# Last down product by token, one key unit beside the expert items, and a shorter setup

### What is the reference?

```python
def first_block(x, ...):
    for i in range(DEPTH):
        x = x + 0.5 * swiglu(rmsnorm(x, ffn_norm[i, 0]), ffn_w_in[i, 0], ffn_w_out[i, 0])
        ...
def second_block(x, ...):
    ...
    ffn = moe_ffn(h2, ...)          # 32 experts, 4 per token
    x = x + gt2 * rms_norm(ffn, g_post_ffn[l])
def memory_cross_attention(h, mem_n, wq, wk, wv, wo):
    ...
    k = (mem_n @ wk).reshape(b, m, XA_HEADS, XA_HEAD_DIM)     # wk: 1024 x 1024
    ...
def third_block(x, mem, ...):
    ...                              # attention and state-space branches, cross attention
    f = conv_ffn(h, ffn_w_up[l], ffn_conv_w[l], ffn_conv_b[l], ffn_w_down[l])   # inner width 2816
    x = x + rms_norm_3(f, norm_ffn_post[l])
    return x
```

### What was edited?

Three independent parts.

1. Setup. Only the first 32 parameter rows (`ffn_norm`) are turned in the setup. The other rows are issued behind the first weights, turned in the first feed-forward after its first unit, and copied to `params` there. The first pair of weight units is issued ahead of the rows.
2. Key unit. The last 256 columns of the memory keys leave the branches. Their weights are loaded at the begin of the expert items, and two pieces of eight matmuls run in items 18 and 19. The branches have 16 native units in place of 17, and their last two now run behind the gate product of the scan.
3. Last down product. Token by token: the hidden parts are stationary, 512 weight columns move. The norm, the sum with the transposed residual and the store follow in the same block, four stores in place of two.

```diff
-            load_rows(sp, 0)
             first.issue(sp, 1)
+            sp.wait_ge(zeroed, 4)
+            parameters.load(sp, 0)
...
+            act.wait_ge(zeroed, 4)
+            parameters.load_first(act)
             act.dma_start(K.consts[:, P:], const[:, P:]).then_inc(consts_in, 16)
+            parameters.load(act, 1)
...
+            pe.wait_ge(parameters.first_in, 16)
+            banks.vacant(pe, first_bank)
+            nc.tensor.transpose(K.ps[0][:, 0:FIRST], parameters.raw[0][0:FIRST, :], K.ident[0:FIRST, 0:FIRST])\
+                .then_inc(banks.full[0], 1)
...
+class ParameterPart(ModulationPart):
+    def turn(self, pe):
+        K, at = self.M.K, self.turned_at
+        self.parameters.await_rows(pe)
+        K.banks.vacant(pe, at)
+        for g, rows in enumerate(self.parameters.raw):
+            m = K.nc.tensor.transpose(K.ps[at[0]][:, g * P:(g + 1) * P], rows, K.ident)
+        m.then_inc(K.banks.full[at[0]], 1)
+    def read_rows(self, act):
+        self.M.K.banks.read(act, self.turned_at)
+        super().read_rows(act)
+    def write_columns(self, dve):
+        K, at, first = self.M.K, self.turned_at, self.parameters.FIRST
+        K.banks.ready(dve, at)
+        K.nc.vector.tensor_copy(K.params[:, first:], K.ps[at[0]][:, first:]).then_inc(K.banks.free[at[0]], 1)
+        super().write_columns(dve)
...
+class KeyUnit:
+    FIRST, PIECES = 18, 2
+    def load(self, sp):
+        sp.dma_start(self.room[:, :, :], self.weights.rearrange("(t p) n -> p t n", p=P)).then_inc(self.loaded.sem, 16)
+    def tensor(self, pe, i, ps):
+        n = i - self.FIRST
+        if not 0 <= n < self.PIECES:
+            return
+        pe.wait_ge(*self.loaded(16))
+        for k in range(DT):
+            m = self.K.nc.tensor.matmul(ps[:, 0:S], self.room[:, k, n * P:(n + 1) * P], self.mem[:, k, :], start=k == 0, stop=k == DT - 1)
+        m.then_inc(self.multiplied.sem, 1)
...
             memory.load(sp)
+            keys.load(sp)
...
-    SCALAR_PIECES, VECTOR_PIECES, TENSOR_PIECES = 11, 17, 16
+    SCALAR_PIECES, VECTOR_PIECES, TENSOR_PIECES = 11, 20, 20
...
             native.multiply(pe, 4)
-            native.multiply(pe, 5)
             state_inputs(1)
             for n in range(Q):
+                native.multiply(pe, 5 + 2 * n)
                 native.multiply(pe, 6 + 2 * n)
-                native.multiply(pe, 7 + 2 * n)
                 state_outputs(n)
                 if n + 2 < Q:
                     state_inputs(n + 2)
-            native.multiply(pe, 14)
+            native.multiply(pe, 13)
...
+            native.multiply(pe, 14)
             native.multiply(pe, 15)
-            native.multiply(pe, 16)
...
+class TokenNorm(Residual):
+    def tensor(self, pe, squares):
+        K = self.K
+        for j, at in enumerate(self.turned_at):
+            K.banks.vacant(pe, at)
+            for q in range(4):
+                t, block = (4 * j + q) % DT, j // 2
+                m = K.nc.tensor.transpose(K.ps[at[0]][:, q * P:(q + 1) * P], K.x[:, t, block * P:(block + 1) * P], K.ident)
+            m.then_inc(K.banks.full[at[0]], 1)
+    def scalar(self, act, out, squares):
+        K, activation = self.K, self.K.nc.scalar.activation
+        K.asteps.eng = act
+        K.asteps.link(activation(self.sums[:, 4:5], K.col("eps"), ACT.Sqrt))
+        for block in range(TB):
+            for b in (2 * block, 2 * block + 1):
+                out.ready(act, b)
+            K.asteps.link(activation(self.junk[:, block * D:(block + 1) * D], K.banks.all[:, block * D:(block + 1) * D], ACT.Square,
+                                     accum_out=self.sums[:, block:block + 1]))
+            activation(self.sums[:, 2 + block:3 + block], self.sums[:, block:block + 1], ACT.Sqrt, bias=K.col("eps"), scale=1.0 / D)\
+                .then_inc(self.roots.sem, 1)
+    def vector(self, dve, out, squares):
+        K, v, link = self.K, self.K.nc.vector, self.K.vsteps.link
+        K.vsteps.eng = dve
+        dve.wait_ge(*self.gain_loaded(16))
+        for block in range(TB):
+            rstd = self.sums[:, 2 + block:3 + block]
+            dve.wait_ge(*self.roots(block + 1))
+            link(v.reciprocal(rstd, rstd))
+            for half in range(2):
+                b, columns = 2 * block + half, slice(half * 512, (half + 1) * 512)
+                v.scalar_tensor_tensor(self.tokens[:, block, columns], K.ps[b][:, :], rstd, self.gain[:, columns], ALU.mult, ALU.mult)\
+                    .then_inc(K.banks.free[b], 1)
+            for half in range(2):
+                b, columns, at = 2 * block + half, slice(half * 512, (half + 1) * 512), self.turned_at[2 * block + half]
+                K.banks.ready(dve, at)
+                K.banks.read(dve, out.at[b])
+                v.tensor_tensor(self.tokens[:, block, columns], self.tokens[:, block, columns], K.ps[at[0]][:, :], ALU.add)\
+                    .then_inc(K.banks.free[at[0]], 1)
...
+def down_unit_by_token(K, weights, hidden, first, full=None):
+    for b in range(4):
+        block, half = divmod(b, 2)
+        for kk in range(2):
+            m = multiply_parts(K, K.ps[b][:, :], [h[:, block * P:(block + 1) * P] for h in hidden(kk)],
+                               [w[:, kk * D + half * 512:kk * D + (half + 1) * 512] for w in weights], first and kk == 0, False,
+                               skip_group_check=True)
...
+                if finish.by_token:
+                    tile = [i * (2 * HIGHS) + (2 * u + kk) for kk in range(2)]
+                    m = down_unit_by_token(K, weights, hidden, first, full)
...
-            with pe.Fori(0, down_trips) as i:
-                for u, unit in enumerate(loop_down):
-                    down(i, peeled + u, unit, u, full=banks.full if u == HIGHS - 1 else None)
+            with nullcontext(range(down_trips)) if finish.by_token else pe.Fori(0, down_trips) as trip:
+                for i in trip if finish.by_token else (trip,):
+                    for u, unit in enumerate(loop_down):
+                        down(i, peeled + u, unit, u, full=banks.full if u == HIGHS - 1 else None)
```

More of the change, by code:

```diff
@@ L13 @@
 import math
-from contextlib import ExitStack
+from contextlib import ExitStack, nullcontext
 import numpy as np
@@ L579 @@
     room = None
+    by_token = False
     def __init__(self, K, scale=None):
@@ L705, in done, with __init__, plan, store @@
         self.K.squares_added.done(1)
+class TokenNorm(Residual):
+    by_token = True
+    def __init__(self, K, a, room, squares, gain, sums, out):
+        self.K, self.a, self.room, self.gain, self.sums, self.out = K, a, room, gain, sums, out
+        self.tokens = flat(room).rearrange("p (b d) -> p b d", b=TB)
+        self.junk = flat(squares)
+        self.gain_loaded, self.roots = K.exps, K.maxima
+        self.written = [K.nc.alloc_semaphore(f"out_written{b}") for b in range(TB)]
+    def plan(self, norm):
+        self.turned_at = [self.K.banks.take(4 + j) for j in range(4)]
+    def load(self, sp):
+        sp.dma_start(self.gain, self.a["norm_ffn_post_3"].broadcast_to([P, D])).then_inc(self.gain_loaded.sem, 16)
+    def tensor(self, pe, squares):
[35 more added lines that the diff above has]
+                    .then_inc(K.banks.free[at[0]], 1)
+    def store(self, sp):
+        K = self.K
+        for block in range(TB):
+            for half in range(2):
+                columns = slice(half * 512, (half + 1) * 512)
+                K.banks.read(sp, self.turned_at[2 * block + half])
+                sp.dma_start(self.out[0, block * P:(block + 1) * P, columns], self.tokens[:, block, columns])\
+                    .then_inc(self.written[block], 16)
+        for block in range(TB):
+            sp.wait_ge(self.written[block], 32)
+    def done(self):
+        self.gain_loaded.done(16)
+        self.roots.done(TB)
@@ L850, in down_unit_by_parts @@
                                    first and kk == 0 and c % 2 == 0, last and kk == 1, skip_group_check=True)
+        if full is not None and b < 3:
+            m.then_inc(full[b], 1)
+    return m
+def down_unit_by_token(K, weights, hidden, first, full=None):
[5 more added lines that the diff above has]
+                               skip_group_check=True)
         if full is not None and b < 3:
@@ L1454, in _ @@
                 next_weights.issue(sp)
+            if finish.by_token:
+                finish.store(sp)
         @block.tensor
@@ L1473, in down, with hidden @@
                 tile = [bass.ds(i * (2 * HIGHS) + (2 * u + kk), 1) for kk in range(2)]
-                down_unit_by_parts(K, (high_place(K, place), ring.part(unit[0])),
-                                   lambda kk: (hid_high[:, tile[kk], :], hid_low[:, tile[kk], :]),
-                                   first, False, full).then_inc(ring.used[unit[0]], 1)
+                weights = high_place(K, place), ring.part(unit[0])
+                def hidden(kk):
+                    return hid_high[:, tile[kk], :], hid_low[:, tile[kk], :]
```

(111 more changed lines are left out.)

21 lines of the change are left out of this document (14 added, 7 removed).

### Where does the old version spend its time?

How to read it: one execution, slowest core, us unless ns; L and a number is a source line. 1 busy time by engine, 2 the same in 40 slices (tenths; PEclk the granted TensorE clock), 3 DMA queues, 4 the chain that set the end, 5 groups by cost and what they waited for, 6 DMA issues and landing times. The chain is left out here.

```text
span 2755.0 us, 41209 instructions
## 1 busy us (share of the span) xinstructions
PE 2622.1 (95%) x16320; PEld 1937.6 (70%) x16321; DVE 1436.5 (52%) x1989; ACT 967.4 (35%) x1180; POOL 9.7 (0%) x16
## 2 busy tenths in 40 slices
PE   7999999999999989799999999999999899998998
PEld 6898988988988977654444444444444478787998
DVE  6845768487478647543244222222122266655884
ACT  4435546365346423411111221121112155234562
POOL 0000000000000000000000000000000000000000
PEclk9999999999999999779999999999999999999999
DMA  7665646647555531569979999999997744342452
GB/s 236 220 229 182 239 138 217 236 159 259 188 195 193 219 140 57 201 233 419 420 291 419 420 420 419 420 420 420 420 417 324 295 126 145 120 171 92 153 198 77
DMA packets 259035, 698.81 MB, mean 254 GB/s; under 512 B 18403, under 2 KB 177839, under 8 KB 209615
## 3 DMA queue, kind: packets, MB, share of 16 engines
q1 hardware_dynamic: 258452, 695.89, 66.6%
q10 hardware_dynamic: 474, 1.37, 0.2%
HBM read 696.16 MB, written 1.05 MB: 253 GB/s over the span
## 5 line engine op out<-in xcount | busy, mean ns | idle before, releaser
L868 DVE TENSOR_TENSOR weight_parts<-weight_slots,weight_parts 128x2048 fp32r<-128x2048 f32 x208 | 473.8, 2288 | 178.1 <-ACT weight_parts L862 176.3
L3335 PE MATMUL bank<-weight_slots,item_x 128*64 128x512 f32 x2176 | 497.6, 605 | 16.9 <-DMA weight_slots<-in_w_mlp 16.9
L862 ACT ACTIVATE weight_parts<-weight_slots 128x2048 fp32r<-128x2048 f32 x208 | 393.7, 1909 | 183.2 <-DMA weight_slots<-in_ffn_w_out 77.3
L1262 PE MATMUL bank<-h_parts,weight_parts 128*128 128x512 f32 x1536 | 384.5, 392 | 1.4 <-DVE u L1252 1.4
L3335 PEld LDWEIGHTS bank<-weight_slots,item_x 128*64 128x64 f32 x2176 | 152.6, 138 | 309.4 <-issue 289.3
L3512 DVE TENSOR_TENSOR expert_sum_then_keys<-bank,expert_sum_then_keys 128x512 f32<-128x512 f32 x136 | 84.4, 683 | 490.9 <-PE bank L3379 490.9
L1262 PEld LDWEIGHTS bank<-h_parts,weight_parts 128*128 128x128 f32 x1536 | 275.0, 188 | 49.6 <-issue 1.6
L880 PE MATMUL bank<-hidden_high,weight_parts 128*128 (+1 forms) x1760 | 306.0, 278 | 3.8 <-DVE weight_parts L868 3.6
L880 PEld LDWEIGHTS bank<-hidden_high,weight_parts 128*128 128x128 f32 x1760 | 267.0, 188 | 4.8 <-issue 4.8
L3366 PE MATMUL bank<-weight_slots,item_act 128*64 128x512 f32 x1088 | 244.4, 602 | 10.3 <-DVE item_act L3505 3.2
L880 PE MATMUL bank<-hidden_low,weight_parts 128*128 (+1 forms) x880 | 243.8, 277 | 0.0
(11 more groups left out here) (595 smaller groups left out, 3137.6 us busy)
## 6 DMA issues: line engine op xcount, KB each, us to landing
weight_slots<-in_w_mlp SPq DMA_DIRECT2D x384, 1024.0 KB, 16.1
weight_slots<-in_ffn_w_in SPq DMA_DIRECT2D x88, 1024.0 KB, 5.2
weight_slots<-in_ffn_w_out SPq DMA_DIRECT2D x44, 1024.0 KB, 7.2
weight_slots<-in_ffn_w_up SPq DMA_DIRECT2D x22, 1024.0 KB, 5.2
weight_slots<-in_a_w_in SPq DMA_DIRECT2D x16, 1024.0 KB, 8.4
weight_slots<-in_w_in SPq DMA_DIRECT2D x16, 1024.0 KB, 6.0
weight_slots<-in_ffn_w_down SPq DMA_DIRECT2D x11, 1024.0 KB, 7.2
weight_slots<-in_a_w_out SPq DMA_DIRECT2D x8, 1024.0 KB, 5.0
```

The lines of the kernel that those rows point to most:

```text
L862: K.nc.scalar.activation(high, source, ACT.Copy).then_inc(K.high_written.sem, 1)
L868: K.nc.vector.tensor_tensor(low, place, high.bitcast(F32), ALU.subtract)\
L1262: K.nc.tensor.matmul(ps, high[k], flat(pair[:, k, :, :]), start=k == 0, stop=False, skip_group_check=True)
L3335: m = nc.tensor.matmul(ps[c // 2][half(c % 2), :], x[:, s, :], ring.slot(s)[:, c * 512:(c + 1) * 512], start=s == 0, stop=s == 7, skip_gro ...
```

### How fast was the old version?

| what | value |
|---|---|
| time, median of 3 runs | 2757.76 us (2756.44 to 2757.83) |
| the profiled execution's own time | 2756.79 us |
| span of the profiled execution | 2755.0 us |
| TensorE (PE) busy | 2622.1 us, 95% |
| VectorE (DVE), ScalarE (ACT) busy | 1436.5 us, 967.4 us |
| DMA share and rate, 1250 to 1300 us (experts) | 1.01, 419 GB/s |
| two expert items next to each other that wait for weights begin at | 2011.95 and 2041.87 us |
| two late expert items that wait for no weights begin at | 2097.30 and 2125.02 us |
| one native unit in the branches, matmuls of 128x256 f32, x32 | 7.07 to 7.17 us |
| eight products of 512 columns, from start to start | 2252.85 to 2254.69 us |
| eight products of 256 columns, from start to start | 2254.69 to 2255.64 us |

### What did the forecast say?

The prediction took TensorE, busy 95% of the span, as the bound and looked for its idle stretches. Gains of 5 + 4 + 9 + 2 = 20 us gave 2738 us, with a range from 2731 to 2746.

### What happened to the run time?

New time over old: 0.9947, so faster.

The changed kernel takes 2745.09 us (median of 6 runs, 2741.26 to 2748.13) where the kernel before takes 2757.1 us in the same comparison; the ratio is 0.9947, with a 95% interval from 0.9937 to 0.9958. It is faster by 12 us in the medians and by 0.53% (0.42 to 0.63%) in the ratio. A second comparison, further down, gives 0.9933 (0.9912 to 0.9954). The profiled execution of the changed kernel took 2748.13 us, the longest of its six; its span is 2746.3 us. One run further down (the key unit alone in the other order) took 3007 us at a mean granted clock of 0.84 and does not enter its ratio.

A forecast was written before the change was run, and what follows sets the result against it.

The forecast's parts named there:

- the end: From the last down product to the end of the span: 5.5 us up to the last addition plus 3 us for the store, 9 us gained.
- the other three terms: Gains forecast outside the kernel's last stretch: 5 us at the start, 4 us in the branches, 2 us in the last down product.
- The product itself: Last down product: about 2 us gained from 512 columns per matmul instead of two times 256.
- The key unit: Branches: one unit of 7.1 us goes, but VectorE's scan chain starts as before, so only 4 us can be gained.
- absorbed: Expert items: two pieces of about 3.5 us each fit before the last weight wait, as items repeat every 29.9 us, not 27.7.
- The setup: Kernel start: with 32 rows and first weights ahead, the operand starts about 7 us earlier; 2 us given back, 5 us gained.
- the 2 us that were set aside: First products: 2 us given back because the other rows land behind 2 MB of weights and ScalarE waits for them.

### Why was the prediction right in its range and too high in its gain?

The prediction was 2738 us with a range from 2731 to 2746. The measured 2745.1 us lies in the range, close to its upper end: it forecast 20 us and the kernel gained 12 us in the medians and 14.6 us in the ratio. In part the range held by luck: the end gained 1.8 us more than was counted, which made up for some of what the other three terms lacked, and without it 2745.1 us would have been 2746.9, outside the range.

**Main cause of the measured gain: the way from the last down product to the end of the span.** The prediction said that token by token the norm's sum is an accumulation on ScalarE, the reciprocal has one column and the transposes need not wait, and counted 9 us from it. It measured 10.8 us: 17.88 us before and 7.04 us after. With the token product, its norm and its store alone on the kernel before, the kernel took 2747.5 us against 2758.8 us (ratio 0.9957, 0.9941 to 0.9974), the greater part of all that was gained. Each term was slightly smaller than counted: the last addition ended 4.5 us behind the product in place of 5.5, the store and the rest 2.6 us in place of 3. The clock has a share in this that was not foreseen: the 16 last transposes of the kernel before, behind 8.27 us without work for TensorE, took 3.65 us at a granted clock of 0.50, and in the changed kernel, directly behind the product, 1.92 us at 1.00, which is 1.7 us of the 10.8. How the rest divides among sum, reciprocal and store was not measured one by one.

**The product itself: 2 us forecast, 0.6 us measured.** From the first to the last start it took 65.8 us before (65.3 in one of four profiles with the old product) and 65.2 us after. The price for 256 and 512 columns had been taken from another stretch. In this product the matmuls of 256 columns started every 117.7 ns and those of 512 every 233.3 ns, so only 2 ns are saved where one takes the place of two.

**The key unit: 4 us forecast, nothing measured; this is the step that failed.** The prediction said that the scan on VectorE sets the end of the branches, and that 4 us are gained there when one unit of TensorE's work moves beside the experts. The first half holds: TensorE did wait 2.9 us for the scan, and with the key unit alone the gate product (the one behind the scan) came 4.3 us earlier. But that alone took 2759.0 us against 2758.8 us (ratio 0.9999, 0.9989 to 1.0009). What was missing in the sum is above all the clock of TensorE. In two of three profiles with the 2.9 us wait the clock stood at 1.2 GHz behind it: the matmuls that read the scan's last products took 3.64 and 2.84 us in place of 1.93, and the unit behind them 4.87 and 4.46 us in place of 3.72, so 2.9 and 1.7 us went. In the third it did not fall there; but there the two products behind the branches, each behind an idle stretch of 2.0 to 2.5 us, took 8.83 us in place of 7.14 (the granted clock in these stretches was 0.88 and 0.86, and 1.00 in the kernel before), and 3.4 us of the 4.3 went; with about 1 us lost at the experts (below) nothing is left. When another native unit was put into the wait for the scan and one more ahead of the gate product, the key unit alone gave 3.9 us (ratio 0.9986, 0.9975 to 0.9997, which overlaps the interval without this order). That is not the clock alone: the first product behind the branches came 6.9 us earlier than in the kernel before, in place of 4.3, because the wait was filled with work, and only then did one of the later products run at the low clock.

Not settled is why the products behind the branches so often ran slow in kernels with the key unit (seven of ten, in five profiles) and once in six without it: that the shift of the work causes it is not shown. With the whole change the other order gave 0.9930 (0.9913 to 0.9946) against 0.9947 and 0.9933 for the given one, which does not tell the two apart.

**The expert items: "absorbed" was nearly right.** The key weights were issued 11.5 us before the first refill, and the two pieces left TensorE about 5 us late, which it had made up before the last wait for weights. But in all five profiles with the pieces the next expert's first slot was filled 30.7 to 31.3 us after that of the expert before it, where it took 29.9 us in the three without them; so the weight stream lost about 1 us. That the pieces are the reason is likely and not shown: all eight profiles have a delay of this size at an earlier expert too. Over the whole stage the five took 987.5 us in the mean and the three without the pieces 985.6 us, with an overlap; the rest of that difference is open.

**The setup: 5 us forecast, 3.6 us measured** with it alone (ratio 0.9987, 0.9977 to 0.9996), and 3.6 to 5.1 us in the profiles at the first product of parts. The size is within the measurement, but the way to it was not the one that was forecast. The operand should have started 7 us earlier; it started 4.8 us earlier, since the setup ends only when SyncE has issued its rows, and behind three loads of 1 MB one of these issues took 6.75 us. The first weights had landed at 13.4 us, 1.3 us ahead of the operand, so it was not they that held it. In return less than the 2 us that were set aside was given back: 1.2 us, from 4.8 us at the operand to 3.6 us at the products of parts. Only 0.5 us of it went to the transposes of the other rows. The other 0.7 us went to the clock: the first 16 matmuls took 6.56 us at a mean granted clock of 0.56, and 5.87 us at 0.62 in the kernel before. ScalarE did wait 2.9 us for the other rows, as was foreseen, but no later product shows it: a product of parts that started at 65.3 us in the kernel before started at 61.7 us, still 3.6 us earlier.

The three parts measured alone (end, key unit, setup) give 0.43, 0.01 and 0.13%, together 0.57%; the whole change gave 0.53% and 0.67%.

### What carries over to other kernels?

Look at the last few microseconds of a span as a path of its own: a layout in which the norm's sum is an accumulation on the free axis, and in which the transposes need nothing of the last product, was worth more here than a whole unit of matmuls in the middle. Work taken from TensorE where another engine sets the end leaves an idle stretch, and its price can include the clock behind that stretch, as in two of three profiles here; put other ready work into the wait in the same step. A block that ends when the DMA queue has issued its last transfer is as long as that issuing, so count the issues behind large loads.

### What did the runs show of the hardware that was not expected?

The same stream of matmuls ran at one of two paces at full clock. The 528 matmuls of a down product in the first block took 60.0 us from the first start to the last in some loops and 62.2 us in others, with a start every 113 or 118 ns, and one pace held for the whole loop. Windows of the kernel before and of the changed kernel, within the same product:

```profile
500.00:520.00 20.00, 20.00 (x179) 20.00 (x178) 9.71 (x5) 5.50 (x3) 0.00 (x0) 1.00 0.15 53
```

```profile
500.00:520.00 20.00, 20.00 (x172) 20.00 (x172) 8.43 (x4) 5.16 (x3) 0.00 (x0) 1.00 0.29 95
```

TensorE is busy throughout and its clock is 1.00 in both, but the first makes 179 matmuls in 20 us and the second 172. Of 32 such products in eight profiles 14 ran at the longer pace of 118 ns, one of four in the kernel before. The changed kernel had three at that pace in its first profile and one in its second, and these products are no part of the change, so this is taken for scatter, of about 2.2 us each. The two more at 118 ns in the changed kernel's first profile make 4.3 us; that is enough to explain why the two profiled spans differ by only 8.7 us where the medians differ by 12. What selects the pace is open.

The clock was no fixed function of the program either: a wait of 2.94 us was accompanied by a low clock in two executions of the changed kernel, and one of 2.95 us, with the key unit alone, by none.
